# Fetched rows split earlier, branch ahead of the last combine, another router chain, filler products, the dense end by chunk

## What was changed

- Expert loop: the fetched rows of the next expert are split (gathered_hi, gathered_lo) one unit earlier, ahead of the split of the last product rows on ScalarE.
- End: each engine takes its branch before the eighth expert's rows are evicted (ScalarE) or split and accumulated (VectorE); the last norm's squares wait for each quarter of x by itself, and the final scaling is shared by VectorE and ScalarE.
- Router: the top two are taken from the unscaled logits, the one-hot rows are made by one operation, and the positions' products and their correction are written in another way.
- keep_warm issues products whose result nobody reads: at the start (zeros), before the first output projection of each layer, and three in the router.
- Front: the identity and the gains are loaded from ScalarE's queue rather than ahead of x in SyncE's; the bias products have 128 rows (96 of zeros) rather than 32.
- The dense part's last unit orders its products by column half, row block and chunk in another way.

```diff
@@ -388,8 +390,6 @@
 
         @block.sync
         def _(sp):
-            sp.dma_start(const[:, 0:P], a["c_const"][:, 0:P]).then_inc(s["ident_in"], 16)
-            sp.dma_start(gains.rearrange("p n k -> p (n k)"), a["p_gains"]).then_inc(s["ident_in"], 16)
             for n in range(2):
                 half = slice(n * TW, (n + 1) * TW)
...
@@ -437,14 +437,16 @@
             again = sp.value_load(more[0:1, 0:1], min_val=0, max_val=1)
             with sp.If(again > 0):
                 experts(NE)
-            for tb in range(TB):
-                sp.wait_ge(s["final"], tb + 1)
+            for tb, done in ((1, "final_second"), (0, "final")):
+                sp.wait_ge(s[done], 1)
                 sp.dma_start(a["out"][0][tb * P:(tb + 1) * P, :], xn[:, tb, :]).then_inc(s["out_store"], 16)
             sp.wait_ge(s["out_store"], 16 * TB)
 
...
         def _(pool):
+            nc.gpsimd.memset(vz[:, 0, 0:S], 0.0).then_inc(s["warm_ready"], 1)
+            pool.wait_ge(s["onehot_zero"], 1)
             pool.dma_start(qk_t[0:BUCKETS, 0:2, :].rearrange("p a b -> p (a b)"), a["c_onehot"]) \
                 .then_inc(s["onehot_in"], 16)
...
@@ -513,6 +515,8 @@
 
         @block.scalar
         def _(act):
+            act.dma_start(const[:, 0:P], a["c_const"][:, 0:P]).then_inc(s["ident_in"], 16)
+            act.dma_start(gains.rearrange("p n k -> p (n k)"), a["p_gains"]).then_inc(s["ident_in"], 16)
             nxt = [0]
...
@@ -835,27 +839,28 @@
             def expert(q, n, last):
 
                 for j, kind, t, half in step_units(last):
-                    if j == NEU - 1:
+                    if j == NEU - 1 and not last:
+                        act.wait_ge(s["to_ready"], q + (1 - n))
                         for i in range(2):
                             act.wait_ge(used, q * NEU + (U0 + NEU - 1 + i))
-                            cols = slice(i * TW, (i + 1) * TW)
-                            if last:
-                                ins = copy(y_hi[:, cols], ps[:, 4 + i, :])
-                            else:
-                                if i == 0:
-                                    act.wait_ge(s["to_ready"], q + (1 - n))
-                                ins = nc.scalar.activation(slot_y[:, cols], ps[:, 4 + i, :], ACT.Copy, scale=slot_w[:])
-                            ins.then_inc(s["y_hi_done"], 1)
+                            nc.scalar.activation(slot_y[:, i * TW:(i + 1) * TW], ps[:, 4 + i, :], ACT.Copy,
+                                                 scale=slot_w[:]).then_inc(s["y_hi_done"], 1)
                     if kind == "gate" and half == 1:
                         gate_silu(q + j // NEU, t)
+                    if (kind, t, half) == ("down", ET - 2, 0) and not last:
+                        gathered_hi(q + 1)
                     if (kind == "gate" and half == 1 and t >= 1) or (kind, t, half) == ("down", ET - 2, 0):
...
                         act.wait_ge(s["hid_t"], q * ET + (turned + 1))
                         copy(hid_hi[:, turned % 2, 0:TW], ps[:, 2, :]).then_inc(s["hid_hi_done"], 1)
                     if j + NSP < NEU or not last:
                         split(q, j + NSP)
-                    if (kind, t, half) == ("down", ET - 2, 1) and not last:
-                        gathered_hi(q + 1)
+
+            def last_rows(q):
+
+                for i in range(2):
+                    act.wait_ge(used, q * NEU + (U0 + NEU - 1 + i))
+                    copy(y_hi[:, i * TW:(i + 1) * TW], ps[:, 4 + i, :]).then_inc(s["y_hi_done"], 1)
...
@@ -874,11 +879,23 @@
             act.wait_ge(s["more_ready"], 1)
             again = act.value_load(more[0:1, 0:1], min_val=0, max_val=1)
             with act.If(again > 0):
+                last_rows(NE - 1)
                 experts(NE)
+                last_rows(2 * NE - 1)
+            with act.Else():
+                last_rows(NE - 1)
             nc.scalar.activation(x_root, x_ms, ACT.Sqrt)
-            norm_squares(4, 0)
-            norm_squares(4, 1)
+            for i in range(2 * TB):
+                tb, n = divmod(i, 2)
+                half = slice(n * TW, (n + 1) * TW)
+                act.wait_ge(s["x_ready"], 13 + i)
+                last = nc.scalar.activation((sil, hid)[tb][:, half], x[:, tb, half], ACT.Square,
+                                            accum_out=x_ss[:, n, tb:tb + 1])
+            last.then_inc(s["ss_done"], 1)
             norm_root(4)
+            act.wait_ge(s["rstd_ready"], 5)
+            act.wait_ge(s["gained"], 1)
+            nc.scalar.activation(xn[:, 1, :], xn[:, 1, :], ACT.Copy, scale=x_rstd[:, 1:2]).then_inc(s["final_second"], 1)
 
 
...
@@ -1186,6 +1203,7 @@
 
             for c in range(DEPTH):
                 if c == 0:
+                    nc.vector.memset(qk_t[:, 0:3, :], 0.0).then_inc(s["onehot_zero"], 1)
                     nc.vector.memset(raw[:, :, 0:CONV - 1], 0.0)
...
@@ -1305,26 +1323,24 @@
             nc.vector.tensor_copy(tok[:, :, 1:2], x_rstd.rearrange("p (b o) -> p b o", o=1))
             nc.vector.memset(tok[:, :, 2:3], 1.0).then_inc(s["y_hi_done"], 2)
             dve.wait_ge(s["logit_done"], 1)
+            raw_logit = ps[:, 1, 0:TB * NE].rearrange("p (b e) -> p b e", b=TB)
             for tb in range(TB):
-                last = nc.vector.tensor_scalar(logit[:, tb, :], ps[:, 1, tb * NE:(tb + 1) * NE], x_rstd[:, tb:tb + 1],
-                                               None, ALU.mult)
+                last = nc.vector.max(top[:, tb, :], raw_logit[:, tb, :])
             link(last)
             for tb in range(TB):
-                last = nc.vector.max(top[:, tb, :], logit[:, tb, :])
-            link(last)
-            for tb in range(TB):
-                last = nc.vector.max_index(route_i[:, tb, :], top[:, tb, :], logit[:, tb, :])
+                last = nc.vector.max_index(route_i[:, tb, :], top[:, tb, :], raw_logit[:, tb, :])
             link(last)
             link(nc.vector.tensor_copy(top_i, route_i[:]))
-            for tb in range(TB):
-                nc.vector.tensor_scalar(oh1[:, tb, :], iota[:, 0:NE], top_i[:, tb, 0:1], None, ALU.is_equal)
-                last = nc.vector.tensor_scalar(oh2[:, tb, :], iota[:, 0:NE], top_i[:, tb, 1:2], None, ALU.is_equal)
-            tt(gap, top[:, :, 1], top[:, :, 0], ALU.subtract)
-            link(last)
-            tt(mask2, oh1, oh2, ALU.add).then_inc(s["gap_ready"], 1)
+            link(tt(chosen, iota[:, 0:NE].rearrange("p (b r e) -> p b r e", b=1, r=1).to_broadcast([P, TB, 2, NE]),
+                    top_i[:, :, 0:2].rearrange("p b (r e) -> p b r e", e=1).to_broadcast([P, TB, 2, NE]),
+                    ALU.is_equal))
+            tt(mask2, oh1, oh2, ALU.add).then_inc(s["mask_ready"], 1)
+            link(tt(gap, top[:, :, 1], top[:, :, 0], ALU.subtract))
+            tt(gap, gap, x_rstd, ALU.mult).then_inc(s["gap_ready"], 1)
+            dve.wait_ge(s["mask_ready"], 1)
+            link(nc.vector.tensor_scalar(away, mask2, -1.0, -2.0 * S, ALU.add, ALU.mult))
             dve.wait_ge(s["pos_done"], 1)
-            link(stt(place, ps[:, 0, 0:16].rearrange("p (b e) -> p b e", b=TB), 1.0, mask2, ALU.add, ALU.mult))
-            nc.vector.tensor_scalar(place, place, 1.0, None, ALU.subtract)
+            tt(place, ps[:, 0, 0:16].rearrange("p (b e) -> p b e", b=TB), away, ALU.add)
             nc.vector.reduce_max(count_max, ps[:, 0, 16:24], axis=AX.X).then_inc(s["acc_done"], 1)
             dve.wait_ge(s["acc_done"], 1)
             nc.vector.tensor_scalar(more[:], count_max, float(P), None, ALU.is_gt).then_inc(s["more_ready"], 1)
...
@@ -1372,31 +1388,32 @@
                 link(stt(slot_to[:], info[:, 2:3], -1.0, spare_id, ALU.mult, ALU.mult))
                 stt(to_row[:], slot_to[:], spare_id, info[:, 0:1], ALU.add, ALU.add).then_inc(s["to_ready"], 1)
 
-            def gathered_lo(q):
-                for b in range(2):
+            def gathered_lo(q, parts):
+                for b in parts:
                     dve.wait_ge(s["gath_hi"], q * 2 + (b + 1))
                     for k in range(4 * b, 4 * b + 4):
                         last = stt(hg_lo[:, k, :], ps[:, 6 + b, (k % 4) * P:(k % 4 + 1) * P], gains[:, 3, k:k + 1],
                                    hg_hi[:, k, :].bitcast(F32), ALU.mult, ALU.subtract)
                     last.then_inc(s["gath_ready"], 1)
...
+            def accumulate(n, signal):
                 dve.wait_ge(s["acc_back"], 16 * (n + 1))
                 for i in range(4):
                     tb, half = divmod(i, 2)
                     dve.wait_ge(s["comb_done"], n * 4 + (i + 1))
                     xx = x[:, tb, half * TW:(half + 1) * TW]
-                    stt(xx, ps[:, COMB[i], :], weight[:, tb, NE - 1:NE], xx, ALU.mult, ALU.add) \
-                        .then_inc(s["acc_done"], 1)
+                    stt(xx, ps[:, COMB[i], :], weight[:, tb, NE - 1:NE], xx, ALU.mult, ALU.add).then_inc(signal, 1)
+
+            def last_rows(q):
+
+                for i in range(2):
```

(93 more changed lines are left out.)

## The computation

```python
for layer in range(2):
    h = rmsnorm(x, attn_norm[layer])
    proj = h @ w_in[layer]
    ...
    mix = jnp.concatenate([out_a, out_b, out_c], axis=-1)      # three mixers
    x = x + mix @ w_out[layer]
    h = rmsnorm(x, ffn_norm[layer])
    x = x + (swiglu(h, ...) if layer == 0 else moe_swiglu(h, router_w, e_gate, e_up, e_down))
return rmsnorm(x, final_norm)

def moe_swiglu(h, router_w, e_gate, e_up, e_down):
    logits = t @ router_w
    top_val, top_idx = lax.top_k(logits, 2)
    gates = softmax(top_val)
    combine = sum(one_hot(top_idx, 8) * gates[..., None], axis=1)
    for e in range(8):
        out = out + combine[:, e:e+1] * ((silu(t @ e_gate[e]) * (t @ e_up[e])) @ e_down[e])
```

## Where the time went without the edit

| | us |
|---|---|
| median of three runs | 1458.4 (1454.82 to 1460.52) |
| profiled execution, its own time | 1459.97 |
| profiled execution, span | 1458.2 |
| PE (TensorE) busy | 1418.2 (97%) |
| DVE (VectorE) busy | 1164.5 (80%) |
| ACT (ScalarE) busy | 989.3 (68%) |
| TensorE's granted clock, mean | 0.991 of full speed |
| PE share of the chain that ended last | 86% |

### Profiler output for the unedited kernel

How to read it: one execution, slowest core, us unless ns; L and a number is a source line. 1 busy time by engine, 2 the same in 40 slices (tenths; PEclk the granted TensorE clock), 3 DMA queues, 4 the chain that set the end, 5 groups by cost and what they waited for, 6 DMA issues and landing times.

```text
span 1458.2 us, 19889 instructions
## 1 busy us (share of the span) xinstructions
PE 1418.2 (97%) x7388; PEld 1197.5 (82%) x7388; DVE 1164.5 (80%) x1022; ACT 989.3 (68%) x949; POOL 48.6 (3%) x46
## 2 busy tenths in 40 slices
PE   8998999999998999999999999999999999999996
PEld 6887999998886888888888888888888888888884
DVE  4977555447967688888988898888889889889886
ACT  5675543335775577777777787777777777777774
POOL 2000000000000000000000000000000000000000
PEclk9999999999999899999999999999999999999998
DMA  9543455365435699999999999999999999999992
GB/s 354 197 145 126 164 189 187 110 189 190 144 100 183 234 367 385 355 387 388 369 368 388 387 352 388 387 350 387 388 355 385 388 379 359 388 387 351 387 388 107
DMA packets 216519, 438.46 MB, mean 301 GB/s; under 512 B 8384, under 2 KB 14672, under 8 KB 216464
## 3 DMA queue, kind: packets, MB, share of 16 engines
q1 hardware_dynamic: 212560, 423.51, 81.0%
q0 software_dynamic: 3904, 14.21, 3.3%
HBM read 429.30 MB, written 8.39 MB: 300 GB/s over the span
## 4 chain that ended last, share of the span: by engine, by line
PE 86%; DVE 7%; ACT 4%; issue 2%; DMA 0%; DVEq 0%; SPq 0%; ACTq 0%
PE ps L1483 83%; PE ps L1885 2%; DVE w_lo L925 1%; ACT w_hi L547 1%; DVE hT_lo L928 1%; DVE w_lo L903 1%; ACT w_hi L528 1%; DVE xn L928 0%; ACT xn L556 0%; PE ps L1868 0%; DVE xdt L925 0%; PE ps L1503 0%; DVE xbc L928 0%; DVE raw L925 0%; DMA x<-x_dram 0%
## 5 line engine op out<-in xcount | busy, mean ns | idle before, releaser
L925 DVE TENSOR_TENSOR w_lo<-stage,w_hi 128x2048 fp32r<-128x2048 f32 (+1 forms) x340 | 766.4, 2271 | 110.5 <-ACT w_hi L547 107.0
L547 ACT ACTIVATE w_hi<-stage 128x2048 fp32r<-128x2048 f32 x336 | 644.6, 1922 | 169.1 <-PE ps L1483 163.3
L1483 PE MATMUL ps<-w_hi,hT_hi 128*128 128x512 f32 (+1 forms) x1088 | 430.5, 396 | 6.0 <-DVE hT_lo L925 4.0
L1483 PE MATMUL ps<-w_hi,hT_lo 128*128 128x512 f32 (+1 forms) x1088 | 421.6, 387 | 0.0
L1483 PE MATMUL ps<-w_lo,hT_hi 128*128 128x512 f32 (+1 forms) x1088 | 420.7, 387 | 0.0
L1483 PEld LDWEIGHTS ps<-w_hi,hT_hi 128*128 128x128 f32 x1088 | 205.0, 188 | 53.2 <-issue 10.8
L1483 PEld LDWEIGHTS ps<-w_hi,hT_lo 128*128 128x128 f32 x1088 | 204.7, 188 | 42.8
L1483 PEld LDWEIGHTS ps<-w_lo,hT_hi 128*128 128x128 f32 x1088 | 205.3, 189 | 38.3
L903 DVE TENSOR_TENSOR w_lo<-stage,w_hi 128x2048 fp32r<-128x2048 f32 (+4 forms) x72 | 146.6, 2041 | 99.7 <-ACT w_hi L528 99.6
L1483 PE MATMUL ps<-w_hi,hid_hi 128*128 128x512 f32 (+1 forms) x536 | 210.8, 393 | 0.0
L1483 PE MATMUL ps<-w_hi,hid_lo 128*128 128x512 f32 (+1 forms) x536 | 208.7, 389 | 0.0
(11 more groups left out here) (237 smaller groups left out, 823.8 us busy)
## 6 DMA issues: line engine op xcount, KB each, us to landing
stage<-e_gate_dram SPq DMA_DIRECT2D x112, 1024.0 KB, 7.9
stage<-e_up_dram SPq DMA_DIRECT2D x112, 1024.0 KB, 8.2
stage<-e_down_dram SPq DMA_DIRECT2D x112, 1024.0 KB, 7.7
stage<-w_in_dram SPq DMA_DIRECT2D x20, 1024.0 KB, 7.0
stage<-w_gate_dram SPq DMA_DIRECT2D x10, 1024.0 KB, 5.1
stage<-w_up_dram SPq DMA_DIRECT2D x10, 1024.0 KB, 5.1
stage<-w_down_dram SPq DMA_DIRECT2D x10, 1024.0 KB, 4.8
stage<-w_out_dram SPq DMA_DIRECT2D x8, 1024.0 KB, 5.1
```

The lines of the kernel that those rows point to most:

```text
L547: return nc.scalar.activation(out, in_, ACT.Copy)
L925: return nc.vector.tensor_tensor(out, a_, b_, op)
L1483: return nc.tensor.matmul(out, lhsT, rhs, start=start, stop=stop, skip_group_check=True)
```

## A guess before measuring

TensorE was taken to bound the kernel, 1418.2 of 1458.2 us busy. Front 3, output projections 2, router 3, expert boundaries 1.5 and end 4.5 us sum to 14 us less: 1444.5 us, range 1438 to 1452.

## Timing with the edit

The kernel now needs 1.3% less time.

The kernel takes 1438.3 us (median of four runs, 1437.1 to 1439.2) against 1456.6 us before (four runs, 1454.1 to 1460.5): a ratio of 0.987, with a 95% interval of 0.9853 to 0.9888, or 18.3 us less. The two profiled executions differ by more, 1437.3 against 1458.2 us of span, because the one of before was among its long ones.

A forecast was written before the change was run, and what follows sets the result against it.

The forecast's parts named there:

- Expert boundaries: Seven boundaries where TensorE waits 0.3 us each, 2.0 in all; splitting fetched rows while ScalarE awaits turned products removes 1.5 us.
- Front: Kernel start: full-height operands and fillers halve the bias products' 7.19 us, x transfers come earlier; 3 us booked after VectorE waits.
- Output projections: In the two output projections, fillers sit inside waits and save about 1 us each, 2 us together.
- Router: Gathers' 6.75 us halve at full clock and the chain shortens; 3 us booked, since the idle stretch may lower the clock.
- The chain up to the gathers: In the router, the shorter chain removes about 1 us.
- End: Kernel end: branch under the last products, squares chasing the combine and final scaling shared by two engines save 4.5 us.
- the branch ahead and the squares behind each update: At the end, branch under the last products and squares chasing the combine: about 3.5 us goes.
- the shared scaling: At the end, sharing the final scaling between two engines, less the new gain product, raises the saving from 3.5 to 4.5 us.
- The way to be slower: In seven loop steps, ScalarE's 2.15 us fetched-row split delays the last product rows' split, 15 us: 1466 us; slower 0.03.

## Looking back

### Why the prediction was right in direction and too small

The forecast was 14 us less, 1444.5 us, counted from 1458.4 us for the kernel before; the four runs of each kernel gave 1456.6 and 1438.3 us, 18.3 us less, at the very lower edge of the range (1438 to 1452). The main causes of the outcome are the clock at the front (with both of its measures taken back the kernel took 1444.6 us) and VectorE's order at the expert boundaries (with the old order alone put back it took 1444.6 us too). Each is worth about 6.3 us against 1438.3, twice and four times what was forecast; a term of 2 us that gave nothing made up for part of that. Point by point, with the stages of the two traces:

- *Expert boundaries, forecast 1.5 us: 6.3.* This step failed most. It took the 2.0 us of the waits for the whole loss. A wait is counted from the drawn end of a product, and products are drawn 0.39 us long while the next one can start after 0.227; one of the two breaks at each boundary showed no wait on its row, and after each break the first product delayed its successor by 0.1 us more. From turned rows to turned rows the loop step fell from 119.83 to 118.92 us. The mechanism was named wrongly too: it was put to ScalarE, but with ScalarE's splits early and VectorE's late the step was 119.85 us. What counts is that half of VectorE's 2.15 us block of row splits is done earlier: TensorE waited first for the rows themselves, then for the weight tile that VectorE split behind them. ScalarE's move only makes that possible.
- *Front, forecast 3 us: 6.4.* Mis-sized. The half speed was seen in the bias products (7.19 us, now 3.97), but not that it lasted on in the first projection, where products started 0.21 us apart until 21.98 us and 0.12 us apart after it. When that projection began, the lead was 4.5 us (12.41 against 16.91), and 1.9 us more came in it. And 0.5 to 1.5 us were set aside for waits for VectorE, of which none came (the lead of 6.43 us at the step sizes' transposes was 6.43 still 30 us later). The granted clock of before is shown as 1.00 from 8 to 22 us, so only the spacing of the products tells it, here in the kernel before:

```profile
21.56 0.41 PE L1483 MATMUL ps<-hT_hi,w_hi 128*128 128x256 f32 x1
21.77 0.37 PE L1483 MATMUL ps<-hT_lo,w_hi 128*128 128x256 f32 x1
21.98 0.28 PE L1483 MATMUL ps<-hT_hi,w_lo 128*128 128x256 f32 x1
22.10 0.28 PE L1483 MATMUL ps<-hT_hi,w_hi 128*128 128x256 f32 x1
```

- *Output projections, forecast 2 us: 0.* Wrong. The clock did come up (0.76 before, 1.00 after, in layer 1) and the second group of products came 0.75 us sooner, but the next transposes waited for the attention's and the state space's rows from VectorE: 27.41 us before, 27.40 after, and 27.42 with the fillers behind the front taken out. This step of the forecast took a shorter wait of TensorE for a shorter stage.
- *Router, forecast 3 us: 4.1.* Right in kind, a little small. The chain up to the gathers was booked at 1 us and gave 2.4 (28.49 us with no fillers behind the front, against 30.92), about 0.5 of it by the clock (an estimate from the two kernels' position products, 0.23 us each at the half level); the rest is the gathers' 5.00 us instead of 6.75, which the forecast had at half of 6.75 less something for the idle stretch.
- *End, forecast 4.5 us: 4.3.* Right in size, in part by luck, as two shares missed in opposite directions: the branch ahead and the squares behind each update gave 4.16 us, not 3.5 (5.40 us between the last update and the mean became 1.24); the shared scaling gave 0.13 us, not 1, since before, VectorE's second half already ran beside the first store. These two shares are read from the two traces; no run takes either back.
- *The way to be slower, ScalarE's row splits delaying the last product rows by 15 us in all:* it didn't come. ScalarE's 2.16 us of row splits fell into a gap of 2.13 us in which it had waited for the turned rows; it starts on those 0.63 us after the turn in both kernels.

### What to carry to other kernels

Read a stall of a pipelined engine from the distance between starts, over a whole period between two equal marks, and not from the wait column: here the column showed 0.3 us of 0.9. In an in-order queue, look for a block of small work in front of an operand that another engine wants: here a block of 2.15 us cost 0.9 us at each of seven boundaries. Moving half of it two weight tiles earlier was worth 6 us, and moving the work of the engine that feeds it was worth nothing by itself. Filler products pay only where TensorE's own speed ends the stage: at the start they did when the bias products had 32 rows (the transposes of the step sizes, which end the front, came at 38.63 us with them and 44.67 without), ahead of the output projections, which end on a VectorE chain, they didn't (27.40 us with them, 27.42 without).

### What the runs showed of the hardware that was not expected

Three things. First, 7.19 us of products from 32 rows behind 3.65 us of transposes did not bring the clock up, while products from 128 rows in the same place did (4.62 us for eight, and the projection behind them at full speed); but behind the fillers 32 rows ran at full speed (3.70 us for eight). Which property of the products decides isn't shown: of the 128 rows 96 are zero, and only these two heights were run.

Second, the same instructions lose the clock in one execution and keep it in another. Behind a pause of 1.4 us in layer 0 the kernel after had in this stretch (window, length, busy time and count of PE, PEld, DVE, ACT and POOL, granted clock, DMA share and GB/s)

```profile
75.00:80.00 5.00, 5.00 (x20) 3.90 (x17) 4.86 (x14) 0.00 (x0) 0.00 (x0) 0.70 0.97 333
```

and the kernel without the first fillers, 0.5 us later with the same instructions,

```profile
75.00:80.00 5.00, 5.00 (x27) 4.11 (x26) 4.86 (x13) 0.27 (x2) 0.00 (x0) 1.00 1.00 367
```

From the products on qk_t ahead of the pause to the first transposes of big behind it, TensorE took 31.6 us (50.70 to 82.28) and 30.0 us (51.17 to 81.17). So one run of a variant can come out faster than the kernel it takes something from: without the first fillers, and with them but bias products of 32 rows, one run each took 1436.8 and 1435.9 us against 1438.3. That two executions of one kernel differ in this way too is likely, but not shown, as one trace of each is kept. The Trainium skill ("TensorE: Matmul & The Clock Gate", Part 1) calls the number of slow products at a kernel's start run-variable for the same kernel; the traces agree, as behind the same fillers four kernels with the same front took 2.32, 2.39, 2.33 and 3.67 us for the sixteen transposes of x, the last being the kernel after (3.65 us without fillers).

Third, behind the branch over the second pass VectorE stood idle for 2.71 us with no wait to show for it. Taken under the last expert's products it costs nothing: VectorE was idle for 1.73 us before its next row split, and TensorE's first combining product came 8.62 us after the last turned rows, against 8.63 before.

On the drawn ends: the Trainium skill ("Perfetto Trace Analysis", Summary: the profiler window per engine type) says that a TensorE row ends at an estimated time. The rows here agree, with 0.39 us drawn and 0.227 us between starts.
